# Head norms of a differential attention: one fp32 product with the block of ones becomes two rounded products over a split of the squares

### What is the reference?

```python
def rms_norm(x, gain):
    xf = x.astype(jnp.float32)
    y = xf * lax.rsqrt(jnp.mean(xf * xf, axis=-1, keepdims=True) + EPS)
    return (y * gain.astype(jnp.float32)).astype(x.dtype)

def diff_project(h, w_in, q_gain, k_gain):
    ...
    proj = jnp.einsum('btd,de->bte', h, w_in)
    q, k, v = jnp.split(proj, [nqk, 2 * nqk], axis=-1)
    q = rms_norm(q.reshape(B, T, DIFF_HEADS, 2, DIFF_HD), q_gain)
    k = rms_norm(k.reshape(B, T, DIFF_HEADS, 2, DIFF_HD), k_gain)
    ...
```

### Which lines change?

The squares of the first 512 columns of each k and q tile are split into a rounded high part (`sq_hi`, a copy by ScalarE behind the evacuation of the tile's second half) and a low part (`sq_low`, `sqq_low`: VectorE subtracts in place, in the memory of the squares). `head_sums` multiplies each by a rounded copy of the ones, accumulating both in one bank, and waits for the low part. The pieces of 64 columns stay fp32. The scratch memory for software DMA is halved, which makes room for the new tiles.

```diff
-        sq = sb("sq", [P, 2, T])
+        whole = ExitStack()
+        sq = sb("sq", [P, 2, T], c=whole)
+        whole.close()
+        sq_low = sb("sq_low", [P, 2, T], F32R)
...
-        sqq = sb("sqq", [P, 2, T], c=d)
+        dq_whole = ExitStack()
+        sqq = sb("sqq", [P, 2, T], c=dq_whole)
+        dq_whole.close()
+        sqq_low = sb("sqq_low", [P, 2, T], F32R, c=d)
+        sq_hi = sb("sq_hi", [P, 2, TP], F32R, c=d)
+        bones_r = sb("bones_r", [P, P], F32R, c=d)
...
# TensorE, head_sums
-                rhs = src[:, piece, 0:TP] if piece < 2 else src[:, :, TP:T]
-                mm(ps[:, head_bank(p, idx), 0:TP if piece < 2 else 2 * TS], bones, rhs, start=True, stop=True).then_inc(hsum_ok, 1)
+                if piece < 2:
+                    if n == 0:
+                        pe.wait_ge(bones_ok, 1)
+                    pe.wait_ge(sq_low_ok, 4 * p + 2 * which + piece + 1)
+                    out = ps[:, head_bank(p, idx), 0:TP]
+                    mm(out, bones_r[:, :], sq_hi[:, piece, :], start=True, stop=False)
+                    mm(out, bones_r[:, :], (sq_low, sqq_low)[which][:, piece, 0:TP], start=False, stop=True).then_inc(hsum_ok, 1)
+                else:
+                    mm(ps[:, head_bank(p, idx), 0:2 * TS], bones, src[:, :, TP:T], start=True, stop=True).then_inc(hsum_ok, 1)
...
# ScalarE, evacuate
                     A_(squares[:, t, s], ps[:, b, 0:HALF], ACT.Square)
                     A_(dst[:, p % 2, t, s], ps[:, b, 0:HALF], ACT.Identity, scale=gain_).then_inc(evac_a, 1)
+                    if half == 1:
+                        act.wait_ge(evac_a, U_EVAC[u])
+                        if kind == "dq" or p:
+                            act.wait_ge(hsum_ok, 6 * p + t + 1 - (0 if kind == "dq" else 3))
+                        act.copy(sq_hi[:, t, :], squares[:, t, 0:TP]).then_inc(sq_hi_ok, 1)
                 if u == LAST_U[n] and then_split:
                     split(n + 2)
...
# VectorE, evacuate
+                if kind in ("dk", "dq") and half == 1:
+                    which, p = int(kind == "dq"), BL[n][1]
+                    dve.wait_ge(sq_hi_ok, 4 * p + 2 * which + t + 1)
+                    TT((sq_low, sqq_low)[which][:, t, 0:TP], (sq, sqq)[which][:, t, 0:TP], f32(sq_hi[:, t, :]), ALU.subtract).then_inc(sq_low_ok, 1)
...
# VectorE, ahead of the attention
             dve.wait_ge(nc_stored, 16)
+            dve.tensor_copy(bones_r[:, :], bones).then_inc(bones_ok, 1)
...
-    nc = bacc.Bacc("TRN2", target_bir_lowering=False, num_devices=1, dynamic_dma_scratch_size=8192)
+    nc = bacc.Bacc("TRN2", target_bir_lowering=False, num_devices=1, dynamic_dma_scratch_size=4096)
```

More of the change, by code:

```diff
@@ L419, in hybrid_stream_step @@
         lam_ok, lam_exp, lam_done = sem("lam_ok"), sem("lam_exp"), sem("lam_done")
+        bones_ok, sq_hi_ok, sq_low_ok = sem("bones_ok"), sem("sq_hi_ok"), sem("sq_low_ok")
         hsum_ok, hlog_ok, hinv_ok, heads_ok = (sem(x) for x in ("hsum_ok", "hlog_ok", "hinv_ok", "heads_ok"))
```

### What did one profiled run look like?

One profiled execution on the slowest core, in us unless ns is written; L12 is line 12 of the kernel. 1 busy time (PEld: TensorE's weight loads), 2 busy tenths in 40 slices (PEclk: granted clock), 3 DMA queues, 4 the chain that ended last, 5 costly groups with the idle time before them and its releaser, 6 DMA issues.

```text
span 1418.3 us, 26320 instructions
## 1 busy us (share of the span) xinstructions
PE 1379.2 (97%) x10896; PEld 1299.5 (92%) x10896; DVE 949.8 (67%) x1591; ACT 653.9 (46%) x1454; POOL 88.2 (6%) x149
## 2 busy tenths in 40 slices
PE   7999999989999999999899999999899999999999
PEld 6878878989999999999888787879899999999999
DVE  4588786469888788778665556465888654554544
ACT  4543344365554354252465565643565552552530
POOL 0000000110000000000300000000300000000000
PEclk9999999999999999999999999999999999999999
DMA  9644543244444544534433234112334223223212
GB/s 381 224 150 145 183 142 97 67 145 154 150 156 141 187 155 136 173 125 151 164 123 104 77 106 150 62 40 82 120 119 149 90 68 112 90 67 113 75 64 107
DMA packets 37582, 182.42 MB, mean 129 GB/s; under 512 B 4246, under 2 KB 6422, under 8 KB 26072
## 3 DMA queue, kind: packets, MB, share of 16 engines
q1 hardware_dynamic: 22552, 126.98, 25.9%
q0 software_dynamic: 14912, 53.78, 10.9%
HBM read 172.82 MB, written 7.91 MB: 127 GB/s over the span
## 4 chain that ended last, share of the span: by engine, by line
PE 84%; DVE 6%; ACT 4%; issue 2%; DMA 1%; POOL 0%; SPq 0%; DVEq 0%; ACTq 0%; POOLq 0%
PE ps L603 25%; PE ps L605 25%; PE ps L604 25%; ACT w_hi L1087 2%; DVE h_lo L1636 1%; DVE sq L1623 1%; PE ps L989 1%; DVE w_lo L1551 1%; DMA a_pro<-in_ada_w 1%; PE ps L1030 1%; PE ps L948 1%; PE ps L1008 1%; PE ps L841 1%; PE ps L837 1%; ACT h_hi L1128 1%
## 5 line engine op out<-in xcount | busy, mean ns | idle before, releaser
L603 PE MATMUL ps<-h_hi,w_hi 128*128 128x272 f32 x2080 | 608.9, 293 | 14.4 <-DVE h_lo L1636 7.5
L605 PE MATMUL ps<-h_hi,w_lo 128*128 128x272 f32 x2080 | 602.8, 290 | 0.0
L604 PE MATMUL ps<-h_lo,w_hi 128*128 128x272 f32 x2080 | 599.0, 288 | 0.0
L603 PEld LDWEIGHTS ps<-h_hi,w_hi 128*128 128x128 f32 x2080 | 392.4, 189 | 27.7 <-DVE h_lo L1636 9.8
L604 PEld LDWEIGHTS ps<-h_lo,w_hi 128*128 128x128 f32 x2080 | 392.9, 189 | 1.2 <-issue 1.0
L605 PEld LDWEIGHTS ps<-h_hi,w_lo 128*128 128x128 f32 x2080 | 391.9, 188 | 0.0
L1087 ACT CAST w_hi<-w_raw 128x2048 fp32r<-128x2048 f32 (+2 forms) x109 | 188.3, 1728 | 197.8 <-PE ps L605 173.0
L1551 DVE TENSOR_TENSOR w_lo<-w_raw,w_hi 128x2048 fp32r<-128x2048 f32 (+2 forms) x109 | 226.8, 2081 | 75.0 <-ACT w_hi L1087 74.5
L603 PE MATMUL ps<-act_hi,w_hi 128*128 128x272 f32 (+1 forms) x704 | 203.6, 289 | 1.0 <-DVE w_lo L1551 1.0
L604 PE MATMUL ps<-act_lo,w_hi 128*128 128x272 f32 (+1 forms) x704 | 203.8, 290 | 0.0
L605 PE MATMUL ps<-act_hi,w_lo 128*128 128x272 f32 (+1 forms) x704 | 203.2, 289 | 0.0
(11 more groups left out here) (260 smaller groups left out, 1626.9 us busy)
## 6 DMA issues: line engine op xcount, KB each, us to landing
w_raw<-in_wst SPq DMA_DIRECT2D x73, 1024.0 KB, 4.9
a_raw<-in_ada_r POOLq DMA_DIRECT2D x56, 512.5 KB, 4.0
w_raw<-in_wst SPq DMA_DIRECT2D x28, 768.0 KB, 4.3
a_raw<-in_ada_g POOLq DMA_DIRECT2D x24, 512.0 KB, 3.5
a_pro<-in_ada_w SPq DMA_DIRECT2D x8, 1024.0 KB, 17.5
v_raw<-in_wst SPq DMA_DIRECT2D x8, 1024.0 KB, 8.3
w_raw<-in_wst SPq DMA_DIRECT2D x8, 512.0 KB, 3.6
xT<-in_xT SPq DMA_DIRECT2D x4, 544.0 KB, 7.0
```

The costliest lines, as they stand in the source:

```text
L603: mm(out, lhs_hi, rhs_hi, start=first, stop=False)
L604: mm(out, lhs_hi, rhs_lo, start=False, stop=False)
L605: return mm(out, lhs_lo, rhs_hi, start=False, stop=last)
```

### How long did it take before?

| | before |
|---|---|
| time, median of 3 (lowest to highest) | 1423.15 us (1420.4 to 1423.75) |
| profiled execution: its time, its span | 1420.34 us, 1418.3 us |
| TensorE products busy | 1379.2 us, 97% of the span |
| VectorE busy | 949.8 us, 67% |
| ScalarE busy | 653.9 us, 46% |
| GpSimd busy | 88.2 us, 6% |
| granted clock of TensorE | 0.995 |
| fp32 sums of `head_sums`, 512 and 64 columns (L948) | 16 and 8, from 728.5 to 921.6 us |

### What happened to the run time?

Run time stayed within half a per cent, up by 0.19%.

| | before | after |
|---|---|---|
| time, median of 13 runs each | 1422.07 us | 1424.85 us |
| ratio after/before, 95% interval | | 1.0019 [1.0012, 1.0027] |
| profiled execution: its time, its span | 1420.34 us, 1418.3 us | 1425.87 us, 1423.9 us |
| ScalarE, VectorE busy | 653.9, 949.8 us | 663.2, 959.8 us |

A forecast was written before the change was run, and what follows sets the result against it. TensorE was taken to bound the kernel where the change acts. Sums give 6.1 us at most; the last q tiles take back about 3.1 and small items about 0.5, leaving about 2.5 us: 1420.6 us expected, range 1416.8 to 1424.8.

The forecast's parts named there:

- a change of less than 0.3%: Whole kernel: time within 0.3% of before, chance 0.62; faster by over 0.3% had 0.27, slower by over 0.3% 0.11.
- What a sum gains: Each of sixteen 512-column head sums on TensorE: 0.86 us becomes about 0.48 us, saving 0.38 us, 6.1 us at most.
- The last q tile of a later pair: In three of four pairs, ScalarE's copy delays split and attention output 0.65 us, swallowing the sum's 0.38 us: about 3.1 us.
- most of this lies off the path: 16 ScalarE copies (about 0.65 us each) and 16 VectorE subtractions (about 0.6 us each) mostly do not delay TensorE.
- The rival that was named: VectorE, behind ScalarE's copy, delays value products 0.8 us in 12 tiles: 10 us lost, about 1430 us; slower over 0.3%: 0.11.
- The copy of the block of ones: This extra copy and the first pair's fifth sum, in a latency-bound stretch, together take another 0.5 us or so.

### Why was the prediction wrong?

The main cause of the slower time is ScalarE's 16 copies. They stand in ScalarE's order ahead of work that TensorE waits for, and so they cost more than the shorter sums give. With the copies alone, added to the kernel before, the time was 1426.82 us against 1422.3 us; with the same copies on VectorE, and all else as in the change, it was 1418.5 us. The forecast was a gain of 2.5 us and the measured loss is 2.8 us; a change of less than 0.3% was given the largest chance, and 0.19% is one, but it went the other way. Of the 5.3 us between them the opening (the stretch of the first pair, which has no attention to run beside it) makes up 2.5 us and the three later pairs 0.9 us; of the other 1.8 us about 1.0 us goes, by an estimate from the clocks of the timed runs, with a lower granted clock, which the forecast left as it was.

- **What a sum gains** was forecast at 0.38 us and is right: an fp32 sum held TensorE for 0.86 us, the two rounded products hold it for 0.46 us. In the third pair TensorE's lateness against the kernel before falls by 0.38 us over the first sum (5.86 to 5.48 us) and by 0.39 us over the third (5.44 to 5.05 us).
- **The last q tile of a later pair** was rightly seen as the place where the copy is on the path. It was forecast that the copy delays the weight split and through it the attention output by 0.65 us, and that the shorter sum vanishes in this wait, and so it was. Lined up with the kernel before, in the third pair, TensorE is 0.66 us later behind this place (distance 5.05 us at 854.57, 5.71 us at 862.20).
- **The step that failed** is "most of this lies off the path", said of the new copies and subtractions, with this tile as the only exception. The opening, which was given the full gain of its sums less some 0.5 us (a gain of 1.0 us), lost 1.53 us. ScalarE was busy there for 12.5 of 14.7 us and just kept up; four copies of 0.62 us made it late. TensorE, which had not stood at all between the second half's first product and the first scores, stood 1.93 us. The first sum stood 0.87 us for its low part, which comes out of ScalarE's copy and a subtraction of 0.69 us behind it. The third sum stood 0.90 us for the Ln of the second, which had slipped behind a copy and a split; with the copies alone, without any low part to wait for, it stood 0.93 us and the opening lost 1.96 us. The forecast had read that TensorE had no gap in the opening, but not that its supplier had almost none.
- **A smaller miss of the same kind**: the second sum of the third pair gained 0.04 us instead of 0.38 us. It takes over the bank of the first sum and stood 0.28 us (to 843.81) for its Ln, which ended at 843.70: the Ln started 1.86 us behind the start of the first sum, where it had started 1.18 us behind it, because the copy had pushed all of ScalarE's order back. With the copies on ScalarE a later pair as a whole gains 0.18 us, where the forecast makes it 4 x 0.38 - 1.03 = 0.49 us; with them on VectorE it gains 1.19 us.
- **The rival that was named**, that VectorE stands in its order ahead of the transposed weights and delays the value products, is not what happened. TensorE's waits for transposed weights come to 1.4 us, in two waits, before as after (from 718 to 925 us). And with 16 more operations on VectorE the kernel was 6.4 us faster than with these operations on ScalarE.
- The copy of the block of ones, for which the forecast set aside part of 0.5 us, cost nothing in the trace: from VectorE's last pair of `h_lo` to its last step on lambda there are 2.37 us before (722.11 to 724.48) and 2.33 us after (725.15 to 727.48). With the DMA scratch halved and nothing else the time was 1421.81 us against 1422.3 us.
- **What stays open**: at the full clock, opening and later pairs account for +1.0 us in the traces, and the timed loss is 2.8 us (by the interval of the ratio 1.7 to 3.8 us). The changed kernel's profile has another 1.5 us where the granted clock falls to half behind two stands of about 1 us, and over all runs its mean clock is lower, 0.9926 against 0.9942. By an estimate from the timed runs the lower clock goes with about 1.0 us of the loss, and 0.8 us have no place; that the change brings the lower clock about was not isolated.

The Trainium skill ("TensorE: Matmul & The Clock Gate", section "Architectural detail: the array is 16× 32×32, not 1× 128×128") says that the queues of ScalarE and VectorE are strictly first in, first out. For ScalarE the rows agree: in the opening the Ln of the second sum, whose products had started at 736.25 and 736.48 us, started at 740.58, within 0.1 us of the end of the 1.90 us split ahead of it (738.77 + 1.90), and that split within 0.1 us of the end of the copy ahead of it (738.24 + 0.62).

### What carries over to other kernels?

Before work is put on an engine because its busy share over the span is low (46% here), read its busy share in the stretch where the work lands, and what comes next in its order: here 0.62 us of copy stood ahead of a 1.90 us split and of results that TensorE waited for. A shorter operation on the bounding engine pays only where that engine does not next wait for a result that the change makes later. Trying the new work on each engine that has room can be worth more than the change itself: here the same copy moved from ScalarE to VectorE turned 2.8 us of loss into 3.8 us of gain.

### What did the runs show of the hardware?

The same 512-column copy took 0.62 us on ScalarE and 0.43 us on VectorE, while VectorE's subtraction of the same size took 0.69 us. The Trainium skill ("VectorE: DVE Perf Modes", section "The perf-mode tier table (the rule you actually need)") has an fp32 copy at twice the rate of an operation with two tensor inputs; the rows agree: from 128 to 512 columns VectorE's rounding copy grew from 0.22 to 0.43 us, and from 512 to 2048 columns its subtraction grew from 0.69 to 2.29 us, which is an estimate of 0.55 and 1.04 ns for each column.

The granted clock of TensorE fell to half behind two stands of 1.02 and 0.99 us with one sum between them, and in another profile (copies on VectorE) behind a stand of 1.00 us that ended at 744.38 us; the latter fall cost 0.9 us. It stayed full behind a stand of 1.65 us in the kernel with the copies alone, and behind a stand of 0.99 us for the same small sum in the changed kernel's first pair (to 747.62 us). So the length of the last stand alone does not decide it; what does can't be read from these runs.
